# Layer 0 of a two-layer decoder trunk: the input projection begins with sixteen weight blocks accumulated by input channels instead of eight

## The chip, the core and the metric

The program runs on one core of one Trainium2 chip and is launched once. Its time is the device time of that launch in microseconds (us), the median of the runs shown. The engines are TensorE (PE in the profile; PEld is its weight load), VectorE (DVE), ScalarE (ACT), GpSimd (POOL) and SyncE (SP), which issues nearly all transfers.

## What is computed

256 tokens of 1024 channels pass two layers. Cut to the part that matters here:

```python
cond = jax.nn.silu(c)
mod = cond @ ada_w[l] + ada_b[l]                       # 6 x 1024
sh1, sc1, g1, sh2, sc2, g2 = jnp.split(mod, 6, axis=-1)
h = rmsnorm(x, norm1_g[l]) * (1.0 + sc1[:, None]) + sh1[:, None]
proj = h @ w_in[l]                                     # 1024 x 6656
rq, rk, rv, rg, aq, ak, av, gate_a, gate_b = jnp.split(proj, cuts, axis=-1)
rq = rotary(...); rk = rotary(...)                     # all 64 dims of 8 heads
ya = head_groupnorm(retention(rq, rk, rv), g) * silu(rg)
aq = rotary(...); ak = rotary(...)
yb = sliding_window_attention(aq, ak, av, sinks)
x = x + g1 * ((sigmoid(gate_a) * ya + sigmoid(gate_b) * yb) @ w_out[l])
# then a second norm, and the PEER retrieval over 16384 experts
```

All of it is float32.

## The kernel before

The weights of the whole program stream through as blocks of 128 x 1024 floats (512 KB). A block lands in one of four slots of `raw` (`RING = 4`), ScalarE rounds it to `w_hi` (`round_hi`, L651; two slots), VectorE makes the rest `w_lo = raw - w_hi` (`low`, L1008; two slots), and TensorE multiplies three times: `w_hi` with the high part of the activations, `w_hi` with their low part, `w_lo` with the high part. The engines have hand-written orders and meet by counters: `hi_ready`, `lo_ready`, `block_done` (a block's products are all issued and done), `out_taken` (a result left PSUM). Block n may be rounded only when block n-2 is done, since they share a slot, and its load may start only when `low` of block n-4 is done.

Layer 0's input projection has 52 blocks (`N_WIN`). Its first eight differ from the rest: block k holds input channels 128k to 128k+127 for the 1024 output columns of the retention queries and keys, and `project_eight` (L1618) accumulates eight outputs in PSUM banks 4 to 7 while the channels of h become ready one chunk of 128 after the other. Those are made in pairs of chunks by VectorE: `first_mods(g)` (L1082) sums the shift and scale of two chunks out of four 512 KB blocks of `ada_w` (L1090; for the last pair TensorE makes the two scales, `first_scales`, L1607), `scale` (L1074) applies them, ScalarE writes the high part `h_hi` (L723), VectorE the low part (`h_low`, L1079). Blocks 8 to 15 are the retention values (`project_v`, L1752), 16 to 25 the attention queries and keys, 26 and 27 the attention values, 28 to 51 the gates.

While these go, the results are worked on at fixed block numbers. `take_eight` (L736) copies banks 4 to 7 to SBUF after block 7. `swap` (L465), on SyncE's queue behind the load of block `SWAP_BEHIND`, exchanges half heads by four small DMAs; `rotate(g)` (L1151) on VectorE uses them at block `ROTATE_AT`; `copy_v` (L746) copies the values; retention runs from block `RET_AT` on as `ret_score`, `decayed`, `ret_sum`, `copy_ret`, `square`, `normed`, `turn_ret`, `scaled`, each a fixed number of blocks later; attention runs from block 29 on with `att_score`, `masked`, `exps`, `probs`, `turn_p`, `copy_p`, `att_sum`. SyncE's queue is strictly in order: a load that stands behind a `swap` is not issued before it.

Of the kernel before, what the change touches and what calls it, by code (L numbers as in the profile page):

```python
# [66 lines left out]
N_BLOCKS = B_V + N_V  # L67
LIFTED = {base + s for base in (B_WQ, N_BLOCKS, N_BLOCKS + B_WQ) for s in range(2)}
# [201 lines left out]
def build(nc, x, c, positions, consts, decay, mask, vectors, ada, win, wout, wq, keys, u, v, u_rows, out):  # L270
    ctx = ExitStack()
    with ctx:
# [170 lines left out]
        def _(sp):  # L443
# [51 lines left out]
            win_first(0)  # L495
            mods_first(3, 1)
            win_first(1)
            for which in range(2):
                mods_first(1, which)
            win_first(2)  # L500
            win_first(3)
            for which in range(2):
                mods_first(2, which)
            win_first(4)
            win_first(5)
            mods_first(3, 0)
            for j in (6, 7):
                win_first(j)
# [3 lines left out]
            for l in range(DEPTH):  # L512
                base = l * N_BLOCKS
                for q, (count, src) in enumerate(srcs):
# [6 lines left out]
                    if q == 0:  # L521
# [9 lines left out]
                        for m in range(RING if l else KC, N_WIN):  # L531
                            if m == (RING if l else KC + 2):
# [111 lines left out]
        def _(act):  # L644
# [58 lines left out]
            def norm(q, sh, n):  # L703
# [13 lines left out]
                for k in range(KC):  # L717
                    if q == 0 and k % 2 == 0:
                        round_hi(k, k % RING)
# [5 lines left out]
                    if q == 0 and k % 2:  # L725
                        round_hi(k, k % RING)
# [9 lines left out]
            def take_eight(n, dst):  # L736

                act.wait_ge(block_done, n + KC)
                for a in range(KC // 2):
                    nc.scalar.copy(dst[:, 2 * a:2 * a + 2, :], bank(4 + a).rearrange("p (a t) -> p a t", a=2)).then_inc(out_taken, 2)  # L740

            for l in range(DEPTH):
# [3 lines left out]
                def copy_v(f):  # L746

                    act.wait_ge(block_done, l * N_BLOCKS + C_RV + 4 * (f + 1))
# [72 lines left out]
                for m in range(N_WIN):  # L821
                    n = l * N_BLOCKS + m
                    if m >= (2 if l else KC - 2):
# [4 lines left out]
                    if m < (2 if l else KC):  # L828
                        continue
# [170 lines left out]
        def _(dve):  # L1000
# [81 lines left out]
            def first_mods(g):  # L1082
# [15 lines left out]
                if by_pe:  # L1098
                    n = SC1 + 2 * g
                    dve.wait_ge(scale_made, g - PE_GROUP + 1)  # L1100
                    st.done(tt(mod[:, 0, n:n + 2], bank(2 + g - PE_GROUP)[:, 0:2], vec[:, V_ADAB + n:V_ADAB + n + 2], ALU.add))
                st.wait()
                gains(0, V_N1, SC1, 2 * g, 2 * g + 2)

# [12 lines left out]
            def norm(q, gain, sc, sh, n):  # L1117
# [26 lines left out]
            for l in range(DEPTH):  # L1144
# [109 lines left out]
                for m in range(N_WIN):  # L1254
# [3 lines left out]
                    if m >= (3 if l else KC - 1):  # L1258
# [25 lines left out]
                    if m in (44, 45):  # L1284
                        take_att(m - 44)
# [294 lines left out]
        def _(pe):  # L1580
# [37 lines left out]
            def project_eight():  # L1618

                for k in range(KC):  # L1620
                    s = k % 2

                    def part(m, w, h):
                        return mm(bank(4 + m // 2)[:, SEQ * (m % 2):SEQ * (m % 2 + 1)], w[:, s, P * m:P * (m + 1)], h[:, k, :],
                                  start=(k == 0 and m % 2 == 0 and w is w_hi and h is h_hi),
                                  stop=(k == KC - 1 and w is w_lo), skip_group_check=True)
                    pe.wait_ge(hi_ready, k + 1)
                    pe.wait_ge(hhi_ready, k + 1)
                    for m in range(KC):
                        part(m, w_hi, h_hi)  # L1630
                    pe.wait_ge(h_ready, k + 1)
                    for m in range(KC):
                        part(m, w_hi, h_lo)
                    pe.wait_ge(lo_ready, k + 1)
                    for m in range(KC):
                        last = part(m, w_lo, h_hi)
                    last.then_inc(block_done, 1)
# [550 lines left out]
```

## Time and profile before

| | us |
|---|---|
| median of 3 runs | 1907.43 (1905.97 to 1910.97) |
| profiled execution | 1905.52 |
| its span | 1903.6 |
| TensorE / VectorE / ScalarE busy in it | 1859.9 / 1587.8 / 989.2 |
| TensorE's first block product, retention values done | 22.8, 79.2 |

The times in the rows are microseconds from the start of the span. A row of the timeline merges equal neighbours (x16), its second number is the length of the merged stretch, and the bracket at its end gives how long the engine had been idle and what ended that. A TensorE row's length includes the drain of the last matmul, so the next row starts before it ends.

### The profile page before, as it was taken

What the parts mean: (1) busy time and instruction counts of PE and PEld (TensorE: products, weight loads), DVE (VectorE), ACT (ScalarE), POOL (GpSimd) and SP (SyncE); (2) the same over time, 40 slices, a digit from 0 to 9 for tenths busy, and PEclk for the clock granted to TensorE, in tenths of its full rate; (3) what the DMA queues carried; (4) which work ended last, traced back from release to release, by engine and by line L of the source; (5) the groups of instructions that cost most, each with busy time, mean ns of one, the idle gap of its engine ahead of it and who ended that gap; (6) DMA issues with size and microseconds to landing.
All of it is one profiled execution on the core that took longest, in us unless ns stands there. A gap on an engine that the chain in (4) does not pass through costs nothing.

```text
span 1903.6 us, 35537 instructions
## 1 busy us (share of the span) xinstructions
PE 1859.9 (98%) x13294; PEld 1803.7 (95%) x13294; DVE 1587.8 (83%) x3192; ACT 989.2 (52%) x1933; POOL 438.6 (23%) x368
## 2 busy tenths in 40 slices
PE   6999999999999999999999999999999999999998
PEld 6899989999999999999988898999999999999998
DVE  7788889989688598898888978898976776888897
ACT  4478455621455455555555775555115554555554
POOL 0000000022455334333100001000226552334330
PEclk9999999999999999999999999999999999999999
DMA  8766765699989899999867746656998888999994
GB/s 340 251 247 214 277 213 185 203 323 362 318 311 336 302 343 358 346 352 346 309 238 265 257 161 211 229 189 220 361 359 275 300 297 303 349 347 356 350 354 157
DMA packets 152160, 547.98 MB, mean 288 GB/s; under 512 B 18080, under 2 KB 18720, under 8 KB 151520
## 3 DMA queue, kind: packets, MB, share of 16 engines
q1 hardware_dynamic: 115168, 412.08, 61.0%
q0 software_dynamic: 36864, 134.23, 19.8%
q8 instruction: 75, 1.23, 0.3%
q14 instruction: 53, 0.43, 0.1%
HBM read 540.74 MB, written 1.57 MB: 285 GB/s over the span
## 4 chain that ended last, share of the span: by engine, by line
PE 74%; DVE 13%; DMA 7%; ACT 3%; issue 2%; POOL 1%; SPq 0%; ACTq 0%; DVEq 0%
PE ps L1717 24%; PE ps L2023 13%; PE ps L2019 9%; PE ps L1601 5%; DVE w_lo L1008 4%; DMA raw<-in_v 4%; PE ps L1597 3%; PE ps L1598 3%; PE ps L1594 3%; PE ps L1988 2%; PE ps L1759 1%; ACT w_hi L651 1%; DMA raw<-in_u 1%; DVE big L1474 1%; PE ps L1915 1%
## 5 line engine op out<-in xcount | busy, mean ns | idle before, releaser
L651 ACT CAST w_hi<-raw 128x1024 fp32r<-128x1024 f32 x460 | 483.6, 1051 | 516.0 <-PE ps L2019 163.1
L1008 DVE TENSOR_TENSOR w_lo<-raw,w_hi 128x1024 fp32r<-128x1024 f32 x460 | 562.2, 1223 | 121.3 <-ACT w_hi L651 118.9
L1717 PE MATMUL ps<-big,raw 128*128 128x192 f32 x3104 | 516.7, 327 | 0.6 <-DMA raw<-in_u 0.5
L1717 PEld LDWEIGHTS ps<-big,raw 128*128 128x128 f32 x3104 | 502.9, 190 | 1.8 <-DMA raw<-in_u 1.6
L614 POOL DMA_INDIRECT hot<-in_v,spare x128 | 199.4, 1558 | 365.5 <-DVE big L1474 314.7
L2023 PE MATMUL ps<-h_both,w_hi 128*128 128x384 f32 x960 | 191.4, 341 | 0.6 <-ACT w_hi L651 0.5
L2023 PE MATMUL ps<-p_both,w_hi 128*128 128x384 f32 x960 | 191.0, 340 | 0.3 <-ACT w_hi L651 0.3
L2023 PEld LDWEIGHTS ps<-h_both,w_hi 128*128 128x128 f32 x960 | 162.9, 189 | 1.6 <-issue 1.0
L2023 PEld LDWEIGHTS ps<-p_both,w_hi 128*128 128x128 f32 x960 | 162.8, 189 | 0.6 <-ACT w_hi L651 0.5
L1597 PE MATMUL ps<-h_both,w_hi 128*128 128x256 f32 (+1 forms) x648 | 160.3, 286 | 1.4 <-ACT big L656 1.2
L1474 DVE SCALAR_TENSOR_TENSOR big<-hot,spare,big 128x1024 f32<-128x1024 f32 x126 | 161.1, 1278 | 0.0
L614 POOL DMA_INDIRECT big<-in_u_rows,spare x85 | 93.9, 1105 | 282.2 <-DMA spare<-big 145.9
L1598 PE MATMUL ps<-h_both,w_hi 128*128 128x256 f32 (+1 forms) x648 | 157.2, 282 | 0.0
L2019 PE MATMUL ps<-h_both,w_lo 128*128 128x192 f32 x1024 | 136.0, 272 | 1.3 <-DVE w_lo L1008 1.2
L2019 PEld LDWEIGHTS ps<-h_both,w_lo 128*128 128x128 f32 x1024 | 133.1, 191 | 2.1 <-DVE w_lo L1008 1.9
L605 POOL TENSOR_TENSOR big<-big 128x256 f32<-128x256 f32 x12 | 12.7, 1079 | 526.8 <-ACT big L688 488.6
L963 ACT ACTIVATE big<-ps 128x192 f32<-128x192 f32 x104 | 34.2, 329 | 185.6 <-PE ps L1717 185.5
L2019 PE MATMUL ps<-p_both,w_lo 128*128 128x192 f32 x992 | 129.6, 272 | 0.4 <-DVE w_lo L1008 0.3
L2019 PEld LDWEIGHTS ps<-p_both,w_lo 128*128 128x128 f32 x992 | 128.1, 191 | 1.1 <-DVE w_lo L1008 1.1
L1597 PEld LDWEIGHTS ps<-h_both,w_hi 128*128 128x128 f32 x648 | 124.0, 191 | 4.1 <-ACT w_hi L651 2.0
L1598 PEld LDWEIGHTS ps<-h_both,w_hi 128*128 128x128 f32 x648 | 124.3, 192 | 0.0
L1601 PE MATMUL ps<-h_both,w_lo 128*128 128x256 f32 (+1 forms) x864 | 120.5, 282 | 0.7 <-DVE w_lo L1008 0.7
(247 smaller groups left out, 2918.9 us busy)
## 6 DMA issues: line engine op xcount, KB each, us to landing
raw<-in_u SPq DMA_DIRECT2D x256, 512.0 KB, 5.0
raw<-in_v SPq DMA_DIRECT2D x256, 512.0 KB, 6.2
raw<-in_win SPq DMA_DIRECT2D x104, 512.0 KB, 4.6
hot<-in_ada SPq DMA_DIRECT2D x62, 512.0 KB, 4.9
big<-in_ada SPq DMA_DIRECT2D x34, 512.0 KB, 7.4
raw<-in_wq SPq DMA_DIRECT2D x32, 512.0 KB, 5.0
raw<-in_wout SPq DMA_DIRECT2D x16, 512.0 KB, 4.5
big<-in_decay SPq DMA_DIRECT2D x2, 1536.0 KB, 8.0
```

The source lines that it names most:

```text
L614: nc.gpsimd.indirect_dma_start(row, None, table, bass.IndirectOffsetOnAxis(spread[:, 0, j:j + 1].bitcast(U32), 0)).then_inc(landed, 16)
L651: nc.scalar.copy(w_hi[:, j % 2, :], raw[:, j, :]).then_inc(hi_ready, covered(n))
L1008: tt(w_lo[:, j % 2, :], raw[:, j, :], w_hi[:, j % 2, :].bitcast(F32), ALU.subtract).then_inc(lo_ready, covered(n))
L1474: stt(mixed, row, dots[:, j:j + 1], mixed, ALU.mult, ALU.add).then_inc(row_used, 1)
L1594: mm(full.rearrange("p (a t) -> p a t", a=2), w, h_both[:, :, k, :], start=(k == 0), stop=False, skip_group_check=True)
L1597: mm(o, w, h_hi[:, k, 0:nd], start=(k == 0), stop=False)
L1598: mm(o, w, h_lo[:, k, 0:nd], start=False, stop=False)
L1601: last = mm(o, w_lo[:, s, P * k:P * (k + 1)], h_hi[:, k, 0:nd], start=False, stop=(k == KC - 1), skip_group_check=both)
L1717: last = mm(bank(E[m % 2])[:, 0:DENSE], raw[:, j, P * k:P * (k + 1)], h_full[:, k, :], start=(k == 0), stop=(k == KC - 1))
L1988: last = mm(o, hot2h[:, b % 2, k, c, :], hot1h[:, b % 2, k // 2, :, k % 2], start=(c == 1), stop=(c == 0))
L2019: return mm(bank(YC[c])[:, 0:nd], vv[:, j % 2, P * c:P * (c + 1)], pp[j // 2][:, j % 2, 0:nd], start=False, stop=False, skip_group_check=True)
L2023: return mm(bank(YC[c])[:, 0:2 * nd].rearrange("p (a t) -> p a t", a=2), w_hi[:, j % 2, P * c:P * (c + 1)], (h_both[:, :, j - 2, 0:nd] if ...
```

## The change

The heads' blocks and the value blocks are merged into one stage of sixteen blocks, `project_first`. For each chunk k of 128 input channels there are two blocks: 2k holds the 1024 value columns, 2k+1 the 1024 query and key columns. The values go to banks 0 to 3 (12 matmuls of 512 columns a chunk), the heads to banks 4 to 7 (24 matmuls of 256). The packing of the weights on the host follows. The number of matmuls is the same.

```diff
+N_FIRST = 2 * KC
-ROTATE_AT = ((9, 10, 11, 12), (4, 6, 8, 10))
-SWAP_BEHIND = ((12, 12, 14, 15), (5, 7, 9, 11))
-RET_AT = (14, 10)
-ANGLE_AT = 13
+ROTATE_AT = ((17, 18, 19, 20), (4, 6, 8, 10))
+SWAP_BEHIND = ((18, 18, 20, 20), (5, 7, 9, 11))
+RET_AT = (20, 10)
+ANGLE_AT = 16
+ATT_SUM_AT = ((43, 44), (40, 43))
+TAKE_ATT_AT = ((45, 46), (44, 45))
...
                 for k in range(KC):
-                    if q == 0 and k % 2 == 0:
-                        round_hi(k, k % RING)
+                    if q == 0:
+                        round_hi(2 * k, 2 * k % RING)
...
-                    if q == 0 and k % 2:
-                        round_hi(k, k % RING)
+                    if q == 0:
+                        round_hi(2 * k + 1, (2 * k + 1) % RING)
...
-                    act.wait_ge(block_done, l * N_BLOCKS + C_RV + 4 * (f + 1))
+                    act.wait_ge(block_done, l * N_BLOCKS + C_RV + 4 * (f + 1) if l else N_FIRST - 1)
...
-                    if l == 0 and m == KC - 1:
+                    if l == 0 and m == N_FIRST - 1:
+                        for f in range(2):
+                            copy_v(f)
                         take_eight(0, pj[:, 0:KC, :])
...
+            def take_scales(g):
+
+                n = SC1 + 2 * g
+                dve.wait_ge(scale_made, g - PE_GROUP + 1)
+                st.link(tt(mod[:, 0, n:n + 2], bank(2 + g - PE_GROUP)[:, 0:2], vec[:, V_ADAB + n:V_ADAB + n + 2], ALU.add))
...
                         if k == 0:
                             rstd_chain(q)
+                            take_scales(PE_GROUP)
                     scale(k).then_inc(scaled_x, 1)
                     if q == 0 and k % 2:
                         for a in (k - 1, k):
                             h_low(q, sh, a)
-                            low(a, a % RING)
+                            for b in (2 * a, 2 * a + 1):
+                                low(b, b % RING)
...
-            def project_eight():
+            def project_first():
 
                 for k in range(KC):
...
+                    def values(w, h, start=False, stop=False):
+                        for t in range(TB):
+                            for c in range(2):
+                                last = mm(bank((M, E)[c][t]), h[:, k, P * t:P * (t + 1)], w[:, 0, V_HALF * c:V_HALF * (c + 1)],
+                                          start=start, stop=stop)
+                        return last
+
+                    def heads(w, h, start=False, stop=False):
+                        for m in range(KC):
+                            last = mm(bank(4 + m // 2)[:, SEQ * (m % 2):SEQ * (m % 2 + 1)], w[:, 1, P * m:P * (m + 1)], h[:, k, :],
+                                      start=start and m % 2 == 0, stop=stop, skip_group_check=True)
+                        return last
+                    pe.wait_ge(hi_ready, 2 * k + 1)
                     pe.wait_ge(hhi_ready, k + 1)
+                    values(w_hi, h_hi, start=k == 0)
+                    pe.wait_ge(hi_ready, 2 * k + 2)
+                    heads(w_hi, h_hi, start=k == 0)
                     pe.wait_ge(h_ready, k + 1)
+                    values(w_hi, h_lo)
+                    heads(w_hi, h_lo)
+                    pe.wait_ge(lo_ready, 2 * k + 1)
+                    values(w_lo, h_hi, stop=k == KC - 1).then_inc(block_done, 1)
+                    pe.wait_ge(lo_ready, 2 * k + 2)
+                    heads(w_lo, h_hi, stop=k == KC - 1).then_inc(block_done, 1)
```

On VectorE the first chunk pair and the start of the second read as follows before. `mod_sum` rows are the sums over `ada_w`, `h_both` rows `h_low`, `w_lo` rows `low`.

```order
L1079 SCALAR_TENSOR_TENSOR h_both<-big,mod,h_both 128x256 [waits hhi_ready]
L1008 TENSOR_TENSOR w_lo<-raw,w_hi 128x1024 [waits hi_ready]
L1079 SCALAR_TENSOR_TENSOR h_both<-big,mod,h_both 128x256 [waits hhi_ready]
L1008 TENSOR_TENSOR w_lo<-raw,w_hi 128x1024 [waits hi_ready]
L1090 ISA big,mod_sum<-big,cond 128x1024 [waits mod_in04]
```

And with the change, with the added wait for the scales in front:

```order
L1109 TENSOR_TENSOR mod<-ps,vec 128x2 [waits scale_made,vec_step]
L1078 SCALAR_TENSOR_TENSOR big<-xT,alpha,big 128x256 [waits vec_step]
L1078 SCALAR_TENSOR_TENSOR big<-xT,alpha,big 128x256
L1083 SCALAR_TENSOR_TENSOR h_both<-big,mod,h_both 128x256 [waits hhi_ready]
L1012 TENSOR_TENSOR w_lo<-raw,w_hi 128x1024 [waits hi_ready] x2
L1083 SCALAR_TENSOR_TENSOR h_both<-big,mod,h_both 128x256 [waits hhi_ready]
L1012 TENSOR_TENSOR w_lo<-raw,w_hi 128x1024 [waits hi_ready] x2
L1094 ISA big,mod_sum<-big,cond 128x1024 [waits mod_in04]
```

Four `low` instead of two now stand ahead of the second pair's sums.

On SyncE the loads (`raw`) and the exchanges (`big<-big`) around the rotations stand like this before, from the load of block 10 on:

```order
L451 DMA raw<-in_win 128x1024 [waits lo_ready] x3
L472 DMA big<-big 32x512 [waits out_taken]
L472 DMA big<-big 32x512 x3
L472 DMA big<-big 32x512 [waits out_taken]
L472 DMA big<-big 32x512 x3
L451 DMA raw<-in_win 128x1024 [waits lo_ready] x2
L472 DMA big<-big 32x512 [waits out_taken,rotated]
L472 DMA big<-big 32x512 x3
L451 DMA raw<-in_win 128x1024 [waits lo_ready]
L472 DMA big<-big 32x512 [waits out_taken,rotated]
L472 DMA big<-big 32x512 x3
```

And with the change, from the load of block 18 on:

```order
L454 DMA raw<-in_win 128x1024 [waits lo_ready]
L475 DMA big<-big 32x512 [waits out_taken]
L475 DMA big<-big 32x512 x3
L475 DMA big<-big 32x512 [waits out_taken]
L475 DMA big<-big 32x512 x3
L454 DMA raw<-in_win 128x1024 [waits lo_ready] x2
L475 DMA big<-big 32x512 [waits out_taken,rotated]
L475 DMA big<-big 32x512 x3
L475 DMA big<-big 32x512 [waits out_taken,rotated]
L475 DMA big<-big 32x512 x3
L454 DMA raw<-in_win 128x1024 [waits lo_ready]
```

Before, the loads of blocks up to 12 stand ahead of the first two exchanges, while TensorE goes on with block 8; now the loads up to 18 do, while it goes on with block 16, and block 21 stands behind all four.

## Rows read from the trace of the kernel before

**Rows 1.** The page, part 1: busy us, share of the span, instructions.

```profile
PE 1859.9 (98%) x13294; PEld 1803.7 (95%) x13294; DVE 1587.8 (83%) x3192; ACT 989.2 (52%) x1933; POOL 438.6 (23%) x368
```

**Rows 2.** Stretches: length, busy us of each engine, granted clock, DMA share, GB/s.

```profile
22.80:52.90 30.10, 26.52 (x194) 26.18 (x194) 27.46 (x49) 11.59 (x15) 0.00 (x0) 0.89 0.89 343
143.70:187.50 43.80, 43.21 (x371) 39.98 (x370) 38.00 (x110) 40.12 (x110) 0.00 (x0) 1.00 0.64 209
40.70:44.10 3.40, 3.40 (x18) 3.40 (x18) 3.40 (x6) 0.34 (x1) 0.00 (x0) 0.50 0.46 147
```

**Rows 3.** Timeline, TensorE: start, length, engine, line, operation.

```profile
19.27 3.70 PE L1614 MATMUL ps<-cond_t,big 128*128 128x1 f32 x32 [1.02 <-DMA big<-in_ada]
22.83 3.12 PE L1624 MATMUL ps<-h_both,w_hi 128*128 128x256 f32 x16
...
30.62 2.14 PE L1624 MATMUL ps<-h_both,w_hi 128*128 128x256 f32 x16 [0.33 <-ACT h_both L723]
...
39.85 3.09 PE L1624 MATMUL ps<-h_both,w_hi 128*128 128x256 f32 x16 [3.25 <-ACT h_both L723]
...
44.29 2.07 PE L1624 MATMUL ps<-h_both,w_hi 128*128 128x256 f32 x16
...
47.16 2.08 PE L1624 MATMUL ps<-h_both,w_hi 128*128 128x256 f32 x16
...
52.92 2.00 PE L1759 MATMUL ps<-w_hi,h_both 128*128 128x512 f32 x8
...
54.76 1.07 PE L1759 MATMUL ps<-w_lo,h_both 128*128 128x512 f32 x4
...
55.66 1.98 PE L1759 MATMUL ps<-w_hi,h_both 128*128 128x512 f32 x8
...
75.45 0.70 PE L1805 MATMUL ps<-big 64*128 64x256 f32 x4
...
76.30 2.13 PE L1759 MATMUL ps<-w_hi,h_both 128*128 128x512 f32 x8
...
78.28 1.09 PE L1759 MATMUL ps<-w_lo,h_both 128*128 128x512 f32 x4
```

**Rows 4.** Timeline, VectorE, first chunk pair's end to the second's.

```profile
23.22 1.22 DVE L1008 TENSOR_TENSOR w_lo<-raw,w_hi 128x1024 fp32r<-128x1024 f32 x1
...
24.36 1.22 DVE L1090 CUSTOM_DVE_ANT_0 big<-big,cond 128x1024 f32<-128x1024 f32 x1
25.50 1.22 DVE L1090 CUSTOM_DVE_ANT_0 big<-big,cond 128x1024 f32<-128x1024 f32 x1
...
30.51 0.48 DVE L1079 SCALAR_TENSOR_TENSOR h_both<-big,mod,h_both 128x256 fp32r<-128x256 f32 x1 [0.18 <-ACT h_both L723]
```

**Rows 5.** Timeline, ScalarE: `h_hi`, a cast that waited for its slot, head copies.

```profile
29.97 0.91 ACT L723 ACTIVATE h_both<-big,mod 128x256 fp32r<-128x256 f32 x2 [1.38 <-DVE big L1074]
...
44.55 1.05 ACT L651 CAST w_hi<-raw 128x1024 fp32r<-128x1024 f32 x1 [3.50 <-PE ps L1624]
...
54.13 2.04 ACT L740 COPY big<-ps 128x512 f32<-128x512 f32 x4
```

**Rows 6.** Timeline, SyncE: the exchanges' issue.

```profile
54.73 5.04 SPq L472 DMA_DIRECT2D big<-big  x8
...
63.31 2.42 SPq L472 DMA_DIRECT2D big<-big  x4
```

**Rows 7.** Line 451 (block loads) between 40 and 130 us.

```profile
DMA to landing us min/median/max: 3.3/4.6/8.6
```

**Rows 8.** Timeline, VectorE: the last of the three steps of a rotation.

```profile
62.60 0.69 DVE L1165 TENSOR_TENSOR big<-big 128x512 f32<-128x512 f32 x1
```

**Rows 9.** ScalarE's groups from 79.1 to 186 us: line, count, busy us, mean ns.

```profile
L780 ACT ACTIVATE big<-big,moment 128x128 f32<-128x128 f32 x16 | 6.6, 483 | 0.0
L771 ACT ACTIVATE big<-big,moment 128x128 f32<-128x128 f32 x16 | 6.4, 401 | 0.4
...
L849 ACT ACT_TABLE_LOAD x1 | 1.3, 1283 | 0.0
```

More of the change, by code:

```diff
@@ L494, in _ @@
                 mods_first(0, which)
-            win_first(0)
             mods_first(3, 1)
[L497 to L505, printed above, removed]
+            for j in (0, 1):
+                win_first(j)
+            for j in (2, 3):
+                win_first(j)
+            for g in (1, 2):
+                for which in range(2):
+                    mods_first(g, which)
+            for j in range(RING, 2 * RING):
+                win_first(j)
             mods_first(3, 0)
-            for j in (6, 7):
+            for j in range(2 * RING, N_FIRST):
                 win_first(j)
@@ L530, in _ @@
                             sp.dma_start(words(W_TRIG, 4 * SEQ), trig_dram).then_inc(trig_in, 16)
-                        for m in range(RING if l else KC, N_WIN):
-                            if m == (RING if l else KC + 2):
+                        for m in range(RING if l else N_FIRST, N_WIN):
+                            if m == (RING if l else N_FIRST + 2):
                                 sp.dma_start(words(W_DECAY, RH * DW), decay).then_inc(tables_in, 16)
@@ L736, in take_eight @@
             def take_eight(n, dst):
-                act.wait_ge(block_done, n + KC)
+                act.wait_ge(block_done, n + N_FIRST)
                 for a in range(KC // 2):
@@ L1257, in _ @@
                         add_wide(m - 1)
-                    if m >= (3 if l else KC - 1):
+                    if m >= (3 if l else N_FIRST - 1):
                         low(n + 1, (m + 1) % RING)
@@ L1283, in _ @@
                         probs(1, m - 38)
-                    if m in (44, 45):
-                        take_att(m - 44)
+                    if m in TAKE_ATT_AT[l]:
+                        take_att(TAKE_ATT_AT[l].index(m))
                     if m in (46, 48, 50):
@@ L1616, in first_scales @@
                 last.then_inc(scale_made, 1)
-            def project_eight():
+            def project_first():
                 for k in range(KC):
[L1621 to L1627, printed above, removed]
+                    def values(w, h, start=False, stop=False):
[10 more added lines that the diff above has]
+                    pe.wait_ge(hi_ready, 2 * k + 1)
@@ L1628, in project_eight @@
                     pe.wait_ge(hhi_ready, k + 1)
-                    for m in range(KC):
-                        part(m, w_hi, h_hi)
+                    values(w_hi, h_hi, start=k == 0)
+                    pe.wait_ge(hi_ready, 2 * k + 2)
+                    heads(w_hi, h_hi, start=k == 0)
                     pe.wait_ge(h_ready, k + 1)
[L1632 to L1636, printed above, removed]
@@ L1749, in _ @@
                 else:
-                    project_eight()
+                    project_first()
                 def project_v(m):
@@ L1876, in att_sum @@
                     last.then_inc(att_out, 1)
-                for m in range(4 if l else KC, N_WIN):
+                for m in range(4 if l else N_FIRST, N_WIN):
                     if C_RV <= m < C_AQ:
@@ L1885, in _ @@
                             pe.wait_ge(v_copied, V_COPIES * l + m - C_AQ + 1)
-                        project(l * N_BLOCKS + m, l * EV + evicted(m) if m >= 4 else None, m % RING, wide(l, m), to=home(m))
+                        project(l * N_BLOCKS + m, l * EV + evicted(m) if m >= (4 if l else C_AQ + 4) else None, m % RING, wide(l, m), to=home(m))
                     at = m - RET_AT[l]
@@ L1900, in _ @@
                         turn_p(1, 2 * (m - 39) + 1)
-                    if m in (40, 43):
-                        att_sum((m - 40) // 3)
+                    if m in ATT_SUM_AT[l]:
+                        att_sum(ATT_SUM_AT[l].index(m))
                 pe.wait_ge(att_taken, 4 * (l + 1))
```

12 lines of the change are left out of this document (4 added, 8 removed).

## The prediction

> **What bounds the kernel now.** I read the page first: TensorE is busy for 98% of the span and no other engine is near that [rows 1], so time that TensorE loses early in layer 0 is not won back by work that was waiting elsewhere; it moves everything behind it. Then the stretches. From 22.8 to 52.9 us, the eight blocks by channels, TensorE has 26.5 busy of 30.1 us and VectorE 27.5 [rows 2]: VectorE sets this stage. The timeline shows where TensorE stands still: at 30.62 for 0.33 us and at 39.85 for 3.25 us, both times for `h_hi` of the next chunk pair, which hangs on VectorE's sums [rows 3]. After the second wait the granted clock is 0.50, which is 1.2 GHz, from 40.7 to 44.1 [rows 2]; 24 matmuls took from 39.85 to 44.29, 4.44 us, where the next 24 took 2.87 (44.29 to 47.16) [rows 3]. A long wait thus costs itself and 1.57 more.
>
> **The stage of sixteen blocks.** A chunk's heads take 2.87 us of TensorE. A value block of twelve matmuls takes 2.74 (52.92 to 55.66), the last four of it 0.90 [rows 3], and both are unchanged in number. A chunk is now 2.87 + 2.74 = 5.61. What changes is who may go when. Both slots of `w_hi` are filled by one chunk. Block n is rounded only when block n-2 is done, and that is now the same kind of block one chunk earlier. Before, a pair had two blocks, and VectorE finished both `low` without waiting for TensorE to finish a chunk of that pair (sums start at 24.36, right behind `low` at 23.22 [rows 4]). Now the pair has four, and the last two need TensorE to be through the pair's first chunk.
>
> Let T be the moment at which TensorE could go on after a pair's first chunk. Its values were done one third of 2.87, 0.96, earlier. A cast starts 0.26 after TensorE goes on (44.55 against 44.29) and takes 1.05 [rows 3, 5], so the cast of the next values runs from T-0.70 to T+0.35. ScalarE then writes `h_hi` (0.91 for two [rows 5], some 0.5 each), and TensorE starts 0.65 after that begins (29.97 to 30.62 [rows 3, 5]): T+1.0. The heads' cast ends at T+1.95 and holds TensorE for another 0.1, so the chunk ends at T+6.8. VectorE does `h_low` (0.48) from T+0.9, `low` of the values, and `low` of the heads after their cast, from T+2.45; a `low` takes 1.14 from start to next start (23.22 to 24.36) [rows 4]. The sums of the next pair start at T+3.6. From the start of four sums to TensorE's first matmul of that pair it was 24.36 to 30.62, 6.26 us [rows 3, 4]: T+9.9. TensorE waits 3.1 us. For the last pair there are two sums less, 1.14 each (24.36 to 25.50 [rows 4]): T+7.6. A pair's first chunk loses only 0.1, as its heads' cast stands behind `h_hi`: 5.7.
>
> The stage is then 4 x 5.7 + 9.9 + 9.9 + 7.6 + 6.8 = 57.0 us at full clock. I take the low clock three times, after the start as before (22.83) and after the two waits of 3.1, nearly that of 39.85: 3 x 1.57 = 4.7. If neither wait lowers it, 3.1 less; if the shorter third one does too, 1.6 more. The start moves: the scale matmuls waited 1.02 for their load until 19.27 and took 3.70 [rows 3]; the load goes one block earlier, so they end at about 21.95. But the first `scale` now waits for them: an addition, a `scale` and `h_hi` to TensorE, about 0.2 + 0.5 + 0.65, give 23.4 instead of 22.83. The stage ends at E = 23.4 + 57.0 + 4.7 = 85.1. Before, the same work ended at 78.28 + 0.90 = 79.2, with 0.85 of retention scores in it (75.45 to 76.30) [rows 3], so 78.3. **First term: +6.8.** The waits for `low` in the old value stage, which go, are within those 78.3.
>
> **The hand-over to block 16.** Nothing of the retention's input has been copied at E. ScalarE first casts block 17 (to E+1.3), then copies the values, four times 0.51, then the heads (2.04 for four [rows 5]); block 16 can start at about E+1.95 and the first head copy is there at E+3.85. Only then can SyncE issue the first two exchanges, 5.04 us for eight [rows 6], and the load of block 19 stands behind them in its queue: E+8.9. Before, the exchanges stood ahead of the load of block 13 while TensorE was at block 8, so the same 5 us were hidden. A block landed 3.3 to 8.6 us after issue, median 4.6 [rows 7]; I take 4.6, since the queue is nearly empty then. Landed E+13.5, cast E+14.55, `low` E+15.8. The second rotation stands behind this `low` on VectorE: three steps of 0.69 [rows 8], E+17.8. The fourth exchange waits for it, 2.42 [rows 6], E+20.2, and the load of block 21 stands behind that: landed E+24.8, cast and first matmul E+26.0. Five blocks of 2.87 and the scores, 0.85, would have brought TensorE there at E+15.2. **Second term: +10.8**, in two waits of some 3 to 4 us ahead of blocks 19 and 21, and +1.6 for the low clock after the second (after the first it falls inside the chain). With both loads at 3.3 the chain is 2.6 shorter, +8.2; at 8.6 it is +18.8.
>
> For this term the Trainium skill has another price: its page "SBUF — State Buffer", section "The DMA setup-cost knee", puts a transfer at a fixed part of about 2 us plus its bytes at 436 GB/s, an estimate of 3.2 us for a block. The trace's quickest block agrees, its median does not. By the page the second term would be +8.0 and the whole sum 2.8 less.
>
> **The later blocks.** Retention starts six blocks later and attention does not move, so ScalarE's late retention work comes upon the softmax. From 143.7 to 187.5, blocks 33 to 42, ScalarE is already busy for 40.1 of 43.8 us [rows 2]. Into these blocks come the last four squares (a quarter of 6.4, 1.6), a table load for the root (1.3) and all of `normed` (6.6) [rows 9]: 9.5; `scaled` was and stays there. 49.6 us do not fit in 43.8. **Third term: +5.8**, between 0, if ScalarE enters this stretch ahead by that much, and 9.5, if none of its 3.7 us of gaps can be used. I count no gain for the blocks 27 to 32 that ScalarE's work leaves. The later `att_sum`, `take_att` and ANGLE_AT move work of the same size along and I put them at nothing; their cover is TensorE's next block of 2.87, and without it each would cost its own wait of a microsecond or so.
>
> **Sum.** 6.8 + 10.8 + 1.6 + 5.8 = +25.0, on the profiled execution's 1905.5: 1930.5. The median of the runs shown is 1.9 above that execution, so 1932.4. The terms' ends: 3.7 + 8.2 = +11.9, that is 1919; 8.4 + 18.8 + 1.6 + 9.5 = +38.3, that is 1946. The likeliest case's own range is 1919 to 1946.
>
> **Rivals.** (a) Faster: sixteen blocks give TensorE enough work to cover the sums, and there is no wait. The stage would be 8 x 5.61 + 1.57 from 23.4, ending at 69.9, 8.4 sooner; with 2.0 for the value copies and the rest hidden, 1901. It decides if the sums begin before T+0.5, since 6.26 later TensorE needs the pair at T+6.8. For it speaks that TensorE's work per pair, 11.2 us, exceeds the four sums and four `low` of a pair, eight times 1.14, 9.1 us, by enough for the small steps; against it that two `low` which need T stand ahead of the sums. 5%.
> (b) No change: the delay is made up later, because something else ends late anyway. TensorE's 98% [rows 1] speak against it. 4%: 1907.
> (c) Only the first stage and the value copies count (+6.8 + 2.0): the loads behind the exchanges land before they are needed and ScalarE stays ahead. 1916. The old order, where the exchanges were hidden, speaks for it; the two blocks of lead instead of four against it. 13%.
> (d) Worse: the late waits add up. A third and fourth low clock (3.2), the full 9.5 on ScalarE (3.7 more), and rotations, decays and sums crowding VectorE in blocks 20 to 28, where four rotations of 2.1 each now meet the `low` of a block (4): +36, 1943. 15%.
> The forecast as worked out has 63%.
>
> The range for 8 in 10 reaches to (c) and over (d): 1914 to 1945. About 0.3%, 5.7 us, can be told from no change; by that (a) is faster, 5%; (b) the same, 4%; the rest slower, 91%.
>
> **What would show it.** In the stage of sixteen blocks: casts that start right after TensorE ends a block, VectorE's sums starting some 3.6 us after a pair's first chunk, two waits of about 3 us for `h_hi` with 1.2 GHz after them, and the last value matmul at 85 us. Then waits of 3 to 4 us ahead of blocks 19 and 21 for casts whose load was issued right behind an exchange. Then ScalarE without gaps from block 33 to 42 and TensorE waiting for casts or copies there. If the sums start during a pair's first chunk, or the loads of blocks 19 and 21 are issued before the exchanges, the first or second term is wrong; if TensorE is dense in blocks 33 to 42, the third.

## The result, and the profile after

| | before | after |
|---|---|---|
| median of the runs, us | 1906.70 (4 runs, 1901.55 to 1910.97) | 1931.47 (4 runs, 1927.39 to 1933.40) |
| profiled execution, us | 1905.52 | 1929.84 |
| last product of the values and heads | 79.2 | 86.5 |
| block 16, 21, 33, 43 begins on TensorE | 79.20, 99.37, 140.57, 184.15 | 88.18, 111.09, 159.88, 208.51 |
| after the output projection (first lifted product) | 240.90 | 267.03 |

The ratio is 1.0127 (95%: 1.0113 to 1.0142): slower by 1.1 to 1.4%. The forecast was 1932.4.

The page's first part, which answers to [rows 1], follows. TensorE is busy for 8.8 us more, and the span is 24.4 longer, so nearly two thirds of the loss is TensorE standing still:

```profile
span 1928.0 us, 35537 instructions
PE 1868.7 (97%) x13294; PEld 1811.3 (94%) x13294; DVE 1588.3 (82%) x3192; ACT 988.5 (51%) x1933; POOL 438.9 (23%) x368
```

TensorE's timeline through the stage of sixteen blocks and the blocks behind it (L1633 values, L1639 heads, L1605 the ordinary blocks; it answers to [rows 3]):

```profile
24.87 2.04 PE L1633 MATMUL ps<-w_hi,h_both 128*128 128x512 f32 x4 [1.47 <-ACT h_both L725]
33.45 1.16 PE L1633 MATMUL ps<-w_hi,h_both 128*128 128x512 f32 x4 [0.75 <-ACT h_both L725]
42.28 1.54 PE L1633 MATMUL ps<-w_hi,h_both 128*128 128x512 f32 x4 [2.96 <-ACT h_both L725]
59.25 1.49 PE L1633 MATMUL ps<-w_hi,h_both 128*128 128x512 f32 x4 [2.98 <-ACT h_both L725]
67.42 1.17 PE L1633 MATMUL ps<-w_hi,h_both 128*128 128x512 f32 x4 [0.74 <-ACT h_both L725]
74.03 1.17 PE L1633 MATMUL ps<-w_hi,h_both 128*128 128x512 f32 x4 [0.75 <-ACT h_both L725]
...
88.18 0.39 PE L1605 MATMUL ps<-h_both,w_hi 128*128 128x256 f32 x1 [1.68 <-ACT big L752]
100.21 0.36 PE L1605 MATMUL ps<-h_both,w_hi 128*128 128x256 f32 x1 [3.13 <-ACT w_hi L653]
111.09 0.53 PE L1605 MATMUL ps<-h_both,w_hi 128*128 128x256 f32 x1 [2.32 <-ACT big L658]
```

What matters is the bracket at each row's end. There is a wait of 1.47 us ahead of the first chunk, two of 3 us ahead of the second and third chunk pair, one of 0.75 ahead of every other chunk, and the waits ahead of blocks 16, 19 and 21. The releaser of the last is named as L658, an eviction, but that stood on ScalarE behind the cast of block 21, ahead of which ScalarE was idle for 7.92 us until its load had landed:

```profile
99.03 1.04 ACT L653 CAST w_hi<-raw 128x1024 fp32r<-128x1024 f32 x1 [6.25 <-DMA raw<-in_win]
109.62 1.04 ACT L653 CAST w_hi<-raw 128x1024 fp32r<-128x1024 f32 x1 [7.92 <-DMA raw<-in_win]
110.57 0.38 ACT L658 ACTIVATE big<-ps 128x256 f32<-128x256 f32 x1
```

What held the loads stands in SyncE's queue (L475 the exchanges, L454 the loads; the second number is the length of the merged stretch; it answers to [rows 6]):

```profile
90.11 5.05 SPq L475 DMA_DIRECT2D big<-big  x8
95.20 1.08 SPq L454 DMA_DIRECT2D raw<-in_win  x2
97.81 7.88 SPq L475 DMA_DIRECT2D big<-big  x8
105.73 0.58 SPq L454 DMA_DIRECT2D raw<-in_win  x1
```

VectorE around the second pair (L1083 `h_low`, L1012 `low`, L1094 the sums; it answers to [rows 4]):

```profile
25.16 2.35 DVE L1012 TENSOR_TENSOR w_lo<-raw,w_hi 128x1024 fp32r<-128x1024 f32 x2
33.34 0.48 DVE L1083 SCALAR_TENSOR_TENSOR h_both<-big,mod,h_both 128x256 fp32r<-128x256 f32 x1 [5.82 <-ACT h_both L725]
33.74 2.35 DVE L1012 TENSOR_TENSOR w_lo<-raw,w_hi 128x1024 fp32r<-128x1024 f32 x2
36.01 1.22 DVE L1094 CUSTOM_DVE_ANT_0 big<-big,cond 128x1024 f32<-128x1024 f32 x1
```

VectorE does nothing for 5.82 us between the two chunks of a pair and then has two `low` and four sums in a row, for which TensorE waits. The change also reorders the first loads (the first four weight blocks ahead of the second pair's `ada_w` blocks); no engine's wait in the stage ends on a load, so none of its loss is put down to this order.

The waits of the later blocks, TensorE's timeline from block 38 on (L1877 turns the probabilities, L1220 and L816 make and copy them):

```profile
181.01 0.66 PE L1877 MATMUL ps<-con,big 128*128 128x128 f32 x4 [0.52 <-DVE big L1220]
190.36 0.66 PE L1877 MATMUL ps<-con,big 128*128 128x128 f32 x4 [1.58 <-DVE big L1220]
192.08 0.63 PE L1877 MATMUL ps<-con,big 128*128 128x128 f32 x4 [1.07 <-ACT big L816]
207.64 1.12 PE L1877 MATMUL ps<-con,big 128*128 128x128 f32 x8 [2.20 <-ACT big L816]
```

And stretches (columns as in [rows 2]): the low clock at the start of the stage, the stage, the low clock behind the waits at 42.28 and 111.09, blocks 33 to 42, and the low clock in them:

```profile
22.50:29.30 6.80, 5.33 (x20) 4.72 (x20) 3.79 (x6) 1.45 (x2) 0.00 (x0) 0.51 1.03 410
...
24.87:86.50 61.63, 51.96 (x288) 45.45 (x288) 37.00 (x56) 20.56 (x25) 0.00 (x0) 0.91 0.63 222
42.98:46.39 3.41, 3.41 (x13) 3.03 (x13) 1.94 (x2) 0.10 (x1) 0.00 (x0) 0.52 0.46 135
111.30:114.71 3.41, 3.41 (x18) 3.41 (x19) 3.38 (x6) 0.52 (x2) 0.00 (x0) 0.53 0.85 267
159.88:208.51 48.63, 43.14 (x339) 40.08 (x337) 39.22 (x123) 46.08 (x131) 0.00 (x0) 0.96 0.58 190
193.20:196.61 3.41, 3.41 (x18) 3.41 (x18) 2.52 (x7) 3.41 (x10) 0.00 (x0) 0.52 0.82 255
```

The blocks 33 to 42 of the kernel before, and of ScalarE's work in them `normed` (L780):

```profile
140.57:184.15 43.58, 42.99 (x367) 39.89 (x365) 39.01 (x122) 38.72 (x111) 0.00 (x0) 1.00 0.65 214
```

```profile
L780 ACT ACTIVATE big<-big,moment 128x128 f32<-128x128 f32 x4 | 1.6, 482 | 0.0
```

The account, from the block starts in the table. To the end of the stage +8.2 (86.5 against the 78.3 of the prediction's equal work). From there to block 33: 73.4 now, 61.4 before, less 0.4 of other work in it (a retention score, 0.85, has moved in; the turning of a retention group, 0.44, out): +11.6. Blocks 33 to 42: 48.6 against 43.6, though 1.5 of work have gone out of them (an attention sum of 1.97 has left, a turning has come in): +6.6. From block 43 to the first lifted product: +1.8, with that attention sum of 1.97 in it: -0.2. Sum 26.2, and 267.03 - 240.90 is 26.1. The medians differ by 24.8, the spans of these two executions by 24.4. The 1.7 between goes behind the output projection: the first lifted products of layer 1 are 25.6 apart (965.68 and 991.28), the next ones 24.5 (1173.98 and 1198.53). The change has no edit there, and why it goes stays open.

### The profile page after: what moved, and what is told of

The parts are those of the page before. It is cut to its first block, busy times and chain, and to the rows that moved or that the text cites. A ratio compares the mean times of both kernels' runs of the same rounds, so it can differ in the third digit from the quotient of the medians.

```text
span 1928.0 us, 35537 instructions
## 1 busy us (share of the span) xinstructions
PE 1868.7 (97%) x13294; PEld 1811.3 (94%) x13294; DVE 1588.3 (82%) x3192; ACT 988.5 (51%) x1933; POOL 438.9 (23%) x368
## 3 DMA queue, kind: packets, MB, share of 16 engines
HBM read 540.74 MB, written 1.57 MB: 281 GB/s over the span
## 4 chain that ended last, share of the span: by engine, by line
PE 69%; DVE 14%; DMA 9%; ACT 5%; issue 2%; POOL 0%; SPq 0%; ACTq 0%; DVEq 0%
PE ps L1733 24%; PE ps L2039 11%; PE ps L2035 8%; DMA raw<-in_v 6%; DVE w_lo L1012 5%; PE ps L1609 4%; PE ps L1605 3%; PE ps L1606 3%; ACT w_hi L653 2%; PE ps L1602 2%; PE ps L2004 2%; PE ps L1775 1%; DVE big L1482 1%; PE ps L1931 1%; PE ps L1633 1%
## 5 line engine op out<-in xcount | busy, mean ns | idle before, releaser
L1012 DVE TENSOR_TENSOR w_lo<-raw,w_hi 128x1024 fp32r<-128x1024 f32 x460 | 561.0, 1223 | 114.6 <-ACT w_hi L653 112.8
L1605 PE MATMUL ps<-h_both,w_hi 128*128 128x256 f32 (+1 forms) x648 | 163.7, 290 | 8.4 <-ACT big L658 3.3
L2039 PEld LDWEIGHTS ps<-h_both,w_hi 128*128 128x128 f32 x960 | 162.8, 189 | 2.9 <-issue 1.7
L1606 PE MATMUL ps<-h_both,w_hi 128*128 128x256 f32 (+1 forms) x648 | 160.6, 286 | 0.0
L1605 PEld LDWEIGHTS ps<-h_both,w_hi 128*128 128x128 f32 x648 | 126.3, 195 | 11.6 <-issue 5.2
L1606 PEld LDWEIGHTS ps<-h_both,w_hi 128*128 128x128 f32 x648 | 126.8, 196 | 0.0
```

Source lines behind the costliest of these rows:

```text
L1012: tt(w_lo[:, j % 2, :], raw[:, j, :], w_hi[:, j % 2, :].bitcast(F32), ALU.subtract).then_inc(lo_ready, covered(n))
L1605: mm(o, w, h_hi[:, k, 0:nd], start=(k == 0), stop=False)
L1606: mm(o, w, h_lo[:, k, 0:nd], start=False, stop=False)
L2039: return mm(bank(YC[c])[:, 0:2 * nd].rearrange("p (a t) -> p a t", a=2), w_hi[:, j % 2, P * c:P * (c + 1)], (h_both[:, :, j - 2, 0:nd] if ...
```

## The experiments

My theory was the prediction's: three places that have nothing to do with each other. Rivals were that the waits have other causes than the named ones, or that one disturbance early in the layer makes all the rest. Times are compared with the 1931.47 of the change and with the kernel before in the same series (1906.06 for the first four, 1904.77 for the last two). The change itself was timed only in a series where the kernel before had 1906.70. Measured against the kernel before of each series, what the experiments save of its 24.8 is therefore smaller: 5.2, 6.3, 3.4, 12.2 and 25.5 us for the first, second, fourth, fifth and sixth, where the differences from 1931.47 below are 5.8, 7.0, 4.0, 14.1 and 27.4. The intervals of the first, second and fourth overlap that of the change (1.0113 to 1.0142), so what these three saved rests on the waits in their traces.

**The sums between the chunks of a pair.**

```diff
-                    if q == 0 and k % 2 == 0:
-                        first_mods(k // 2)
-                        if k == 0:
-                            rstd_chain(q)
-                            take_scales(PE_GROUP)
+                    if q == 0 and k == 0:
+                        first_mods(0)
+                        rstd_chain(q)
+                        take_scales(PE_GROUP)
...
                             for b in (2 * a, 2 * a + 1):
                                 low(b, b % RING)
+                            if a == k - 1 and k < KC - 1:
+                                first_mods(k // 2 + 1)
```

> The changed kernel with one thing moved: VectorE makes the next pair's sums between the two chunks of a pair, behind the first chunk's two w_lo, instead of behind the second chunk's. My theory: the waits of 2.96 and 2.98 us ahead of the second and third pair come only from the place of the sums on VectorE. VectorE stands idle for 5.8 us between a pair's chunks (its row at 33.34), and four sums are 4 x 1.14 = 4.6 us, so they fit. Both waits shrink to the 0.75 that every chunk has (-4.4), and with them go the two low-clock stretches behind them (2 x 1.57 = -3.1): 7.5 us less, about 1924, and the last value and head products at about 79 instead of 86.3. Rival: the sums wait for the ada_w blocks or for TensorE itself in another way, so the same waits stay under another name: no change, 1931. Second rival: the clock falls in this stage whatever the waits are: only 4.4 less, 1927.

1925.66 us, ratio to before 1.0095 (1.0069 to 1.0121), so 5.8 less than the change. TensorE's timeline of this kernel at the third pair's first chunk (the second pair's is at 38.66, with the same 0.75), and at blocks 16, 19 and 21:

```profile
45.28 1.16 PE L1634 MATMUL ps<-w_hi,h_both 128*128 128x512 f32 x4 [0.75 <-ACT h_both L725]
79.29 0.39 PE L1606 MATMUL ps<-h_both,w_hi 128*128 128x256 f32 x1 [1.68 <-ACT big L752]
91.23 0.36 PE L1606 MATMUL ps<-h_both,w_hi 128*128 128x256 f32 x1 [3.04 <-ACT w_hi L653]
101.99 0.43 PE L1606 MATMUL ps<-h_both,w_hi 128*128 128x256 f32 x1 [2.21 <-ACT big L658]
```

VectorE now sums from 26.65 to 31.3, in its old idle time:

```profile
24.39 2.35 DVE L1012 TENSOR_TENSOR w_lo<-raw,w_hi 128x1024 fp32r<-128x1024 f32 x2
26.65 1.22 DVE L1094 CUSTOM_DVE_ANT_0 big<-big,cond 128x1024 f32<-128x1024 f32 x1
...
```

The stage runs from 24.09 to 77.61 (79.29 less the wait of 1.68): 53.5 us instead of 61.6, -8.1, and from 26 to 79 the clock is 0.99. (The 7.5 less that were expected are for the whole time, which fell by 5.8.) So the place of the sums makes the two long waits, and the low clock follows them: the rival of a clock that falls anyway is out. The waits at blocks 19 and 21 are the same ones (3.04 and 2.21), and a further one of 2.31, with an eviction as releaser, came at block 22 with a low clock behind it, which took back a part.

**The loads ahead of the exchanges.**

```diff
-SWAP_BEHIND = ((18, 18, 20, 20), (5, 7, 9, 11))
+SWAP_BEHIND = ((20, 20, 21, 22, 23, 24, 25, 27, 29), (5, 7, 9, 11, 21, 23, 25, 27, 29))
+ROTATE_ATT = ((21, 22, 24, 26, 28), (20, 22, 24, 26, 28))
...
-                                if m == (SWAP_BEHIND[l][g] if g < 4 else C_AQ + 2 * (g - 4) + 5):
+                                if m == SWAP_BEHIND[l][g]:
...
-                    if m in (20, 22, 24, 26, 28):
-                        rotate(4 + (m - 20) // 2)
+                    if m in ROTATE_ATT[l]:
+                        rotate(4 + ROTATE_ATT[l].index(m))
```

> The changed kernel with the exchanges of half heads two places later in SyncE's queue (behind the loads of blocks 20, 20, 21, 22 instead of 18, 18, 20, 20), and those of the attention heads, which share their buffers, moved behind blocks 23, 24, 25, 27, 29, with their rotations at blocks 21, 22, 24, 26, 28. Everything else is as in the changed kernel. My theory: the waits of 3.13 us ahead of block 19 and of 2.32 us ahead of block 21 come from the loads of blocks 19 to 21 standing behind exchanges that wait for ScalarE's copies and for VectorE's rotations. With the loads ahead both waits go, and the two low-clock stretches behind them; what is left are waits of 1 to 2 us each for w_lo, because VectorE's rotations now stand between the low parts. Block 21 starts some 6 us sooner after the end of the sixteen blocks, and the whole is 6 to 9 us less: about 1924. Rival: ScalarE's copies of heads and values hold blocks 19 and 21 (the profile names ScalarE as releaser of both waits): no change, 1931.

1924.51 us, ratio 1.0092 (1.0067 to 1.0116), 7.0 less than the change. TensorE's waits in it from block 16 to 23:

```profile
87.08 0.39 PE L1606 MATMUL ps<-h_both,w_hi 128*128 128x256 f32 x1 [1.68 <-ACT big L753]
102.40 1.21 PE L1610 MATMUL ps<-h_both,w_lo 128*128 128x256 f32 x8 [1.39 <-DVE w_lo L1013]
104.33 0.70 PE L1822 MATMUL ps<-big 64*128 64x256 f32 x4 [0.72 <-DVE big L1174]
115.14 1.22 PE L1610 MATMUL ps<-h_both,w_lo 128*128 128x256 f32 x8 [0.99 <-DVE w_lo L1013]
```

Its SyncE queue has the loads of blocks 18 to 20 in front of the first exchange:

```profile
81.08 6.12 SPq L455 DMA_DIRECT2D raw<-in_win  x3
89.00 5.70 SPq L476 DMA_DIRECT2D big<-big  x8
```

The waits ahead of blocks 19 and 21 are gone, though ScalarE copies as before, so the rival that its copies hold them is out. From 87.08 to 118 the clock is 1.00. Block 21 begins 19.8 us after the end of the sixteen blocks instead of 24.6, 4.8 sooner where some 6 were expected, and block 33 is 5.8 sooner (67.6 after it instead of 73.4). So about half of the second term's 11.6 goes with the exchanges. The rest is in the main the wait of 1.68 for the value copies, which stays, and VectorE's rotations, which now stand between the low parts and cost 1.39, 0.72 and 0.99. The edit also moves the first two exchanges of the attention heads and their first rotation, so it is not the order of the loads alone that was tried.

**The late retention alone, in the kernel before.**

```diff
-RET_AT = (14, 10)
+RET_AT = (20, 10)
+ATT_SUM_AT = ((43, 44), (40, 43))
+TAKE_ATT_AT = ((45, 46), (44, 45))
```

> The kernel before, with nothing of the change but the retention six blocks later (scores from block 20 on instead of 14) and the two attention sums and their takes later as in the change (43, 44 and 45, 46). The stage of eight blocks, the value blocks, the rotations and the exchanges stay as before. My theory: the third term stands by itself: ScalarE's squares, root and normed come upon the softmax, and the waits of the blocks 33 to 44 (3.3 us for copies of the probabilities, 2.1 for the probabilities, a low-clock stretch of 1.6) appear here too: 6 to 7 us more than before, about 1913. Rival: those waits are an echo of the disturbed blocks 16 to 21, which leave ScalarE and VectorE behind; without that disturbance ScalarE has its work of the blocks 27 to 32 done early and nothing is lost: 1907.

1914.74 us, ratio 1.0041 (1.0025 to 1.0058): 4.8 to 11 us slower than before, 8.7 by the medians. TensorE's waits from 93 us to the end of the output projection (engine, line, for whom: us in total, times, longest), L1863 and L1832 being the turning of the probabilities and of the retention:

```profile
PE ps L1863 <- ACT big L816: 3.4, 2, 2.3
PE ps L1863 <- DVE big L1214: 2.1, 2, 1.6
PE ps L1832 <- ACT big L791: 0.8, 2, 0.4
```

And the same stretch of the kernel before:

```profile
...
PE ps L1861 <- DVE big L1212: 0.5, 2, 0.3
...
```

And stretches of this kernel, blocks 33 to 42 and the start:

```profile
141.56:190.17 48.61, 42.18 (x338) 38.55 (x337) 39.23 (x123) 46.06 (x131) 0.00 (x0) 1.00 0.58 189
21.40:28.20 6.80, 6.80 (x34) 6.80 (x34) 6.62 (x10) 3.52 (x5) 0.00 (x0) 0.50 1.02 408
```

The waits of the change's later blocks (0.52, 1.58, 1.07, 2.20) come back one for one (0.52, 1.57, 1.07, 2.32) in a kernel whose blocks 16 to 21 have no wait. The echo is out; the third term stands by itself. The low clock that was expected with them did not come: it is 1.00 in the whole of these blocks, and still they take 48.61 us, as in the change (48.63); TensorE waits for 0.8 more in them, for the turning of the retention. So the low clock of the change is no loss of its own in these blocks; ScalarE is busy for 46.1 us in both, and the next experiment tries whether that sets their length. The 8.7 of the medians is more than this term: in the profiled execution 1.5 us come from before block 16 (at 79.84 with a retention score of 0.85 less in front of it, 79.20 before), where the edit changes nothing else and the low clock lasted longer, at the start and behind a wait of 1.94 at 65.23.

**`normed` on GpSimd.** The sixteen steps of layer 0 leave ScalarE.

```diff
+            def normed(l):
+                pool.wait_ge(gn_shift, l + 1)
+                for g in range(4):
+                    for i in range(4 * g, 4 * g + 4):
+                        last = nc.gpsimd.tensor_scalar(ro_tok[:, i, :], ro_tok[:, i, :], moment[:, 3, i:i + 1],
+                                                       moment[:, 0, i:i + 1], ALU.mult, ALU.add)
+                    last.then_inc(gn_normed, 1)
...
-                    if 15 <= at < 19:
+                    if l and 15 <= at < 19:
                         normed(at - 15)
```

> The changed kernel with layer 0's sixteen normed steps (a scale and a shift per head on 128 x 128) taken from ScalarE and given to GpSimd, which stands idle there. My theory: ScalarE's 39.6 busy of 46.4 us in the blocks 33 to 42 fall by the 6.6 us of normed, and the waits there for probabilities and their copies (5.4 us in sum) and the low-clock stretch behind them (1.6) nearly go: 5 to 6.5 us less, about 1926. Rival: VectorE is the bound there, which the profile names for the waits of 0.52 and 1.58 us at 181 and 190, or GpSimd slows it: no change or more, 1931 to 1934.

1927.44 us, ratio 1.0109 (1.0084 to 1.0133), 4.0 less than the change; at this size the interval alone would not tell it from nothing. The waits tell it. TensorE's, from 113 us to the end of the output projection:

```profile
...
PE ps L1888 <- DVE big L1231: 1.4, 2, 1.2
PE ps L1888 <- ACT big L827: 1.4, 1, 1.4
```

And its blocks 33 to 42 in a row of stretches:

```profile
159.95:204.38 44.43, 41.51 (x339) 38.65 (x337) 40.22 (x123) 40.36 (x115) 8.17 (x16) 1.00 0.63 203
```

The probabilities and their copies (L1888) cost 2.8 instead of 5.4. The ten blocks take 44.4 us instead of 48.6, 4.2 less, with ScalarE busy for 40.4 instead of 46.1. (The 39.6 of 46.4 in the expectation was read from 146.3 to 192.7, which are not the blocks 33 to 42 of the change.) One more wait, of 1.5, stands at block 22, outside the edit's reach. GpSimd took 8.2 us for the sixteen, 0.51 each, beside ScalarE's exponentials. That VectorE alone is the bound there is out; that it has a share is not, since a wait of 1.2 for it stayed.

**The stage block by block.** TensorE finishes a chunk's values before its heads, VectorE spreads the sums, ScalarE writes `h_hi` first.

```diff
                     values(w_hi, h_hi, start=k == 0)
-                    pe.wait_ge(hi_ready, 2 * k + 2)
-                    heads(w_hi, h_hi, start=k == 0)
                     pe.wait_ge(h_ready, k + 1)
                     values(w_hi, h_lo)
-                    heads(w_hi, h_lo)
                     pe.wait_ge(lo_ready, 2 * k + 1)
                     values(w_lo, h_hi, stop=k == KC - 1).then_inc(block_done, 1)
+                    pe.wait_ge(hi_ready, 2 * k + 2)
+                    heads(w_hi, h_hi, start=k == 0)
+                    heads(w_hi, h_lo)
...
+                                some = ((0,), (1,), (2, 3)) if g < PE_GROUP else ((0,), (1,), ())
+                                first_mods(g, some[at], at == 2)
```

> The changed kernel with the stage of sixteen blocks in another order, the rest untouched: TensorE does a chunk's values with all three products and then its heads with all three, instead of values and heads in turn; VectorE makes the next pair's sums one or two at a time behind the first three low parts of a pair; ScalarE writes h_hi ahead of the values' cast. My theory: the two slots of w_hi and the place of the sums are all that costs time here. With blocks in whole, the cast of the next values runs beside 2.87 us of heads, so the 0.75 us ahead of every chunk go as well as the two waits of 3 us and their low clock: 8 x 5.6 + 1.6 from 24.9 ends at 71.3 instead of 86.3, and the waits ahead of blocks 19 and 21 stay: 14 to 15 less, about 1917. First rival: VectorE is the bound of a dense stage, since a pair wants 4 x 1.22 + 4 x 1.14 and the small steps of it, 11.7 us against TensorE's 11.2: waits for w_lo of 0.5 a pair, 1919. Second rival: the weights come too late for a dense stage (the loads of blocks 4 to 7 are issued at 26 to 36 us while the DMA engines are full): no more than the sums alone gave, 1925.

1917.33 us, ratio 1.0065 (1.0048 to 1.0081), 14.1 less than the change. The stage in a row of stretches:

```profile
22.83:70.90 48.07, 48.07 (x288) 43.13 (x288) 38.16 (x57) 21.32 (x25) 0.00 (x0) 0.94 0.83 301
```

TensorE is busy for the whole of the 48.07 us; the clock of 0.94 is the low stretch at the start. So neither VectorE nor the late loads bound it, and the sixteen blocks can be had without a wait; all of the first term, and some 7 us of the stage before besides (70.90 against 78.3), was order. The waits behind it (1.67, 3.04, 2.30 at blocks 16, 19, 21) are the change's.

**All of it together.** The stage block by block; the last pair's two scales in a bank of the heads, so that the first values need not wait for VectorE to take them; the value copies and half of the head copies ahead of the cast of block 17; the exchanges and rotations later, the last squares one block earlier; `normed` on GpSimd. In numbers, beside the edits above:

```diff
-SWAP_BEHIND = ((18, 18, 20, 20), (5, 7, 9, 11))
+SWAP_BEHIND = ((20, 20, 21, 22, 23, 24, 26, 27, 29), (5, 7, 9, 11, 21, 23, 25, 27, 29))
+ROTATE_ATT = ((22, 23, 25, 26, 28), (20, 22, 24, 26, 28))
-ANGLE_AT = 16
+ANGLE_AT = 14
```

> All causes taken away together: the stage block by block with the sums spread; the scales of the last pair in a bank of the heads, so that the first value matmuls don't wait for VectorE to take them; the value copies and half of the head copies ahead of the cast of block 17; the exchanges behind the loads of blocks 20, 20, 21, 22 and those of attention behind 23, 24, 26, 27, 29 with the rotations at 22, 23, 25, 26, 28; the angles at block 14; normed on GpSimd, and the last squares a block earlier. My theory: the three terms are separate places, so that what each experiment gave adds up: 14 in the stage, 1.4 at its start, 1.7 at block 16, 5 to 7 at blocks 19 and 21, 5 in the later blocks: 27 to 29 less than the changed kernel, 1903, which is 3 below the kernel before (ratio 0.998) with TensorE dense but for waits of 1 to 2 us around blocks 20 and 40. Rival: the terms hang together: with a denser stage VectorE (four rotations, the low parts, the decays) and ScalarE come later to what follows, and the waits reappear there: 1910 to 1915, slower than before.

1904.07 us against 1904.77 of before, ratio 0.9987 (0.9976 to 0.9999): 27.4 less than the change, where the parts were expected to add to 27 to 29. Against the kernel before it is a gain of at most 0.24%, less than what counted as a difference in the prediction. TensorE's waits from the stage's start to 250 us:

```profile
PE ps L1635 <- DVE w_lo L1028: 2.4, 2, 1.4
...
PE ps L1905 <- ACT big L830: 1.4, 1, 1.4
...
PE ps L1849 <- DVE big L1199: 0.7, 1, 0.7
...
```

The first and the last are VectorE's rotations in blocks 19 and 20, the second the copies of probabilities: they are what is left of the second and third term. The parts that were timed one by one make 25.1 (14.1, 7.0, 4.0), or 21.9 against the kernel before of their series; all together it is 27.4, or 25.5. So the places add up within the noise. The small edits of this kernel were not timed one by one, and how the other 2 to 4 us divide among them stays open.

The dense stage does not make the whole faster than the kernel before by what it wins. Block 16 begins at 71.53 against 79.20, with a retention score of 0.85 less done, so 6.8 us ahead; the first lifted product comes at 238.67 against 240.90, 2.2 ahead. By the account used above, blocks 16 to 32 give back 3.6, mostly in the three waits for the rotations (1.01, 1.40 and 0.71), and blocks 33 to 42 another 1.1. To that extent the waits did reappear, as the rival had it.

## Why the prediction was right

**The stage.** Forecast +6.8, found +8.2. Its length was forecast as 61.7 us (85.1 - 23.4) and is 61.6. The steps hold too: with T = 32.70 (33.45 less 0.75), the second chunk ended at 39.32, T+6.6 (forecast T+6.8), the sums began at 36.01, T+3.3 (T+3.6), the next pair's products at 42.28, T+9.6 (T+9.9), after a wait of 2.96 (3.1). Ahead of the last pair TensorE went on at T+7.35 (66.68 to 74.03; forecast T+7.6). What was off is the start: 24.87 instead of 23.4. From the end of the scale products to the first values it was 1.47, as forecast (1.45), but the products ended later: in that execution the root had come 1.3 later than in the one of before (19.54 against 18.28). In the first, second, fourth and fifth experiments, with the same 1.47, the first values began at 24.09, 24.13, 24.93 and 22.83, so the start moves by 2 us from one execution to the next, and 23.4 lies within that. The low clock lasted from 22.5 to 29.3 and cost 2.1 inside the stage, where I had taken one stretch of 3.4 and 1.57. That is not the change's doing either: the third experiment, with the start of the kernel before, has 0.50 for 6.8 us too, and of the eight traces only that of the kernel before has 3.4 (23.6 to 27.0). A microsecond or two of the +8.2 thus belongs to the two executions.

**The hand-over.** Forecast 10.8 + 1.6 = 12.4, found 11.6. Block 16 began at E+1.7 (E+1.95), the exchanges at E+3.6 (E+3.85), the loads of blocks 19 and 20 at E+8.7 (E+8.9), the load of block 21 at E+19.2 (E+20.2), and block 21 at E+24.6 (E+26.0). The chain is the one forecast. The difference is the landing: the casts of blocks 19 and 21 began 3.83 and 3.89 after the issue of their loads, where I took the 4.6 of [rows 7]. At block 21 the loss is +9.4 (24.6 - 15.2) where I had 10.8. With 1.6 for the low clock behind block 21 (0.53 from 111.3 to 114.7) it is 11.0 of the 11.6. The second experiment shows that the place of the exchanges made about half of the term. The value copies were moved only together with everything else, and the waits for the rotations were taken away in no run.

The Trainium skill ("SBUF — State Buffer", section "The DMA setup-cost knee") led to an estimate of 3.2 for the landing and of +8.0 for this term; the measured 3.83 and 3.89, and +9.4, lie between that and what I took.

**The later blocks.** Forecast +5.8; the ten blocks take 5.05 longer, +6.6 with the 1.5 of TensorE's work that left them. The mechanism is the one forecast: ScalarE is busy for 46.1 of the 48.6 us, the third experiment has the same figures without the rest of the change, and the fourth takes 5.7 of ScalarE's work away and gains 4.2. The sum was mis-sized in two places that nearly cancelled, which is luck. ScalarE's work, put at 49.6 by [rows 2, 9], is 46.1. I had read 143.7 to 187.5 as blocks 33 to 42, but these run from 140.57 to 184.15, and ScalarE has 38.7 there and not 40.1; and 7.4 came in and not 9.5, mostly because four of the sixteen `normed` (1.6) stood in them already. On the other side I let ScalarE work without gaps, and 2.5 us of gaps were left.

**The rivals.** (a), sums covered by TensorE's work, failed by its own condition: the sums began at T+3.3 and not before T+0.5. The first and fifth experiments show how it would have gone. (c) took the loads to land in time; they were issued 5.1 us after the first exchange, which stood ahead of them. (d) was forecast at +36 with ScalarE's 9.5 in full and VectorE crowded in blocks 20 to 28; VectorE cost TensorE 0.17 and 0.34 there. (b), a delay made up later, left -0.2 behind block 43 and the unexplained 1.7 behind the projection. Sum: 26.1 by the block starts, +24.8 by the medians, +25.0 forecast. The three terms hold each by itself; that their errors (-1.4, +0.8 and -0.8) and the 1.7 leave the sum within 0.2 is luck.

## What to carry to other kernels

When blocks that share two slots are done in turns, ask for each producer which event frees its slot, and put the work that waits for nothing (here the sums) in front of the work that does. In a strictly ordered queue, a transfer that waits for a result belongs behind the next loads that do not; how far behind depends on who then waits for the transfer (here VectorE's rotations). A stage that is moved takes its helper engines' work along: sum their busy time where it arrives before moving it.

## What the runs showed of the hardware

The low clock did not follow every wait. In the change it followed the waits of 2.96, 2.98, 3.13 and 2.32 us on TensorE and the pair of 1.58 and 1.07, but the wait of 2.20 at 207.64 had 1.00 behind it, from 208.7 to 215.5. Its length alone does not tell: in the fifth experiment a wait of 3.04 at 84.50 had 1.00 behind it, in the third one of 1.94 at 65.23 had 0.50, from 65.7 to 69.1. Before the stage the low stretch lasted 6.8 us (22.5 to 29.3 in the change) in all traces but that of the kernel before, which has 3.4. In blocks 33 to 42 a low clock cost nothing that shows: they took 48.63 us with one in the change and 48.61 without one in the third experiment. GpSimd needed 0.51 us for a scale and a shift on 128 x 128 (8.2 for sixteen), where ScalarE takes 0.41 (6.6 for sixteen), with no wait for it seen in TensorE's rows.
